# Key weights packed in 128-partition tiles and multiplied in 32x32 array tiles, with heads grouped by four

## The chip, the cores and the metric

The kernel runs on the 8 cores of one Trainium2 chip. All cores get the same weights; each works out 32 of the 256 tokens and they don't exchange anything. The metric is the device time of the slowest core in microseconds. An execution's time is given beside the span, which is the time from the first to the last instruction on a core.

## What is computed

One layer of an encoder over 256 tokens of width 2048, cut to what matters here:

```
h = LN(x)
[qa|ka|va|qd|kd|vd] = h @ w_in            # 12 dilated heads (128 wide), 4 differential heads
dilated head:      rope on the first 32 of 128 dims of q and k; softmax over a mask of three windows
differential head: q and k are two maps of 64 dims, rope on the first 16 of each;
                   A = softmax(q1 k1) - lam * softmax(q2 k2); A @ v
h = LN(alpha*h + headwise_rms(heads) @ w_out)
h = LN(alpha*h + PEER(h))                 # top 16 of 128x128 experts per head: gathered rows of peer_u, peer_v
```

So each head has 32 rotated dims (a differential head 2 x 16) and 96 unrotated ones (2 x 48). 16 heads have 16 x 96 unrotated key columns.

## The kernel before, in words

The keys of the unrotated dims are never computed. For each head the scores of the own 32 tokens are q (W_k^T h^T) = (q W_k^T) h^T: `weights_of_queries` multiplies the queries with the key weights, which gives 32 x 2048 "weights of the queries" per head, `turn_weights` transposes them, and `scores` multiplies them with all 256 tokens (`hT`). hT and the turned weights are kept as a high and a low part, and three products are added. The rotated 32 dims go the usual way: keys for all tokens (`rotated_keys`), rope, and one product more at the end of `scores`.

A batch i (0 to 3) holds four heads, one of each group of 32 partitions: heads i, 4+i, 8+i, 12+i. The fourth is differential. Its second map is in a place of its own: a fifth product per chunk c (L1124), a fifth turn (`qw_map`, `qwT_map`), and a fifth batch of scores (i = PER) at the end that holds the second maps of all four differential heads. `maps_T` and `add_maps` bring the two maps together after the transposes of the probabilities.

**Ring.** Weights come through a ring of 12 slots of 1 MB, [128, 2048] f32, loaded by SP in one order: 4 tiles of rotated key weights, 8 of query weights (heads' pair 0), 8 tiles of unrotated key weights, one per head, of 96 partitions (768 KB), again 8 query tiles and 8 key tiles for pair 1, then 16 of w_v, 16 of w_out, 16 of w_query. SP waits before tile t until PE has used tile t - 12 (`wait_used`, semaphore `w_used`). Behind them come 64 gathers of 1 MB on GpSimd's queue (peer_u, peer_v), into the slots and other free room.

**Key product (L1116, L1124).** For each chunk c of 512 columns, four matmuls with a stationary operand of 96 x 32 write to the four groups of 32 partitions of one PSUM bank, one per head, and one more for the second map. The banks alternate (QW_BANKS 0 and 1, bank 2 for the map), and ACT and DVE copy each chunk out (`qw_out`, L527, L772) while PE does the next. Then PE turns a chunk (four 128x128 transposes, L996), ACT writes the high part (L537), DVE the low part (L778).

**Order on PE.** It is written out by hand: weights 0, turn 0, weights 1, most of scores 0, turn 1, rest of scores 0, scores 1 with the second pair's queries (L1063) between its steps, weights 2 woven with the last steps of scores 1, and so on; scores(PER) and scores(3) come last. Then z = P h (`weigh_tokens`, L1223 to L1231) for 16 column blocks d, and behind each `values` (L1258), which multiplies z with tile d of w_v and frees the slot. Then w_out (L990), LN, w_query (L1333), top-k, the gathers.

In a profile each f32 matmul stands as two records and two weight loads, the ones on fp32r data as one.

## Time and profile before

| | |
|---|---|
| median of 3 runs | 504.04 us (503.28 to 506.62) |
| profiled execution, its own time | 506.62 us |
| span of the slowest core (core 1) | 506.6 us |
| spans of the 8 cores | 493.4 to 506.6 us |
| PE busy, weight loads | 306.8 us, 144.0 us |
| DVE, ACT, POOL busy | 182.7, 65.8, 101.3 us |
| bytes moved by DMA on the core | 155.41 MB, mean 307 GB/s |

The shares of busy time are averages over stages. The tables by slice and by window tell more: in each stretch, what DMA moved, its share, and the clock that PE was granted.

### The profile page before, as it was taken

The numbers are of one execution on the slowest core, as the hardware profiler recorded it, in microseconds if no ns is written. First come the engines' busy times: TensorE is split into PE (matmuls) and PEld (weight loads), VectorE is DVE, ScalarE is ACT, GpSimd is POOL, SyncE is SP. The second block draws the span as 40 slices with busy tenths as digits, with TensorE's granted clock in tenths as the row PEclk, the third lists the DMA queues.
The fourth block names the chain that finished last, engine by engine and source line by source line (L and its number), as shares of the span: only waits on it lengthen the run. The fifth ranks groups of instructions, "written<-read, shape, count | busy, mean of one in ns | idle before, by whom it ended". The sixth has DMA issues, their size and how long they took to land.

```text
span 506.6 us, 5397 instructions; the slowest of 8 cores (493.4 to 506.6 us)
## 1 busy us (share of the span) xinstructions
PE 306.8 (61%) x2288; PEld 144.0 (28%) x2288; DVE 182.7 (36%) x364; ACT 65.8 (13%) x151; POOL 101.3 (20%) x76
## 2 busy tenths in 40 slices
PE   7499968966869999999474642100000156666672
PEld 2268513833418877742021211000000000000000
DVE  1778613302124432220020600899999600000002
ACT  1334104200314232120000200100000000000000
POOL 0100000000000000000000073188888822310000
PEclk9999969985979999987758855555555555555556
DMA  7999999999999349999999999999999999999991
GB/s 179 361 340 332 230 237 327 331 223 219 280 342 334 130 146 331 336 340 329 339 352 343 347 325 338 326 347 349 337 340 335 342 330 347 347 334 332 333 415 67
DMA packets 22644, 155.41 MB, mean 307 GB/s; under 512 B 2518, under 2 KB 2774, under 8 KB 4054
## 3 DMA queue, kind: packets, MB, share of 16 engines
q1 hardware_dynamic: 12960, 87.30, 55.3%
q0 software_dynamic: 9216, 67.11, 38.4%
q10 hardware_dynamic: 444, 0.66, 0.5%
q8 instruction: 18, 0.29, 0.2%
q14 instruction: 6, 0.05, 0.0%
HBM read 154.80 MB, written 0.26 MB: 306 GB/s over the span
## 4 chain that ended last, share of the span: by engine, by line
DMA 33%; PE 31%; issue 13%; POOL 11%; another core or an unknown queue 7%; DVE 3%; ACT 1%; SPq 0%; POOLq 0%; DVEq 0%
DMA ring<-w_k 14%; POOL rows L457 10%; DMA rows<-peer_v,pick_row 10%; DMA ring<-w_query 7%; PE bank L990 4%; PE bank L1258 3%; DMA h<-x 3%; PE bank L1116 2%; PE bank L1151 2%; PE bank L1223 2%; PE bank L1042 2%; PE bank L1152 2%; PE bank L1153 2%; PE bank L1043 2%
## 5 line engine op out<-in xcount | busy, mean ns | idle before, releaser
L990 PE MATMUL bank<-rows,spread_coef 128*32 128x512 f32 x256 | 60.9, 1045 | 107.2 <-DMA rows<-peer_v,pick_row 107.2
L974 DVE CUSTOM_DVE_ANT_0 rows<-rows,x_rep 128x2048 f32<-128x2048 f32 x32 | 71.2, 2282 | 2.3 <-DMA rows<-peer_u,pick_row 2.3
L457 POOL DMA_INDIRECT rows<-peer_u,pick_row x32 | 46.3, 1447 | 58.3 <-DVE pick_row L949 50.2
L457 POOL DMA_INDIRECT rows<-peer_v,pick_row x32 | 50.6, 1580 | 34.2 <-PE bank L990 29.3
L990 PEld LDWEIGHTS bank<-rows,spread_coef 128*32 128x32 f32 x256 | 6.4, 139 | 162.4 <-DMA rows<-peer_v,pick_row 162.4
L886 DVE BATCH_NORM_STATS2 wide_stats<-bank 128x6 f32<-128x512 f32 x2 | 1.4, 698 | 127.1 <-PE bank L990 127.1
L443 POOL TENSOR_TENSOR rms<-rms,mhalf 128x4 f32<-128x4 f32 x1 | 1.0, 1017 | 200.0 <-DVE rms L878 200.0
L1116 PE MATMUL bank<-ring,qT_rest 96*32 96x512 f32 x128 | 33.2, 742 | 12.8 <-DMA ring<-w_k 12.8
L1333 PE MATMUL bank<-ring,h1T 128*32 128x256 f32 x256 | 24.5, 535 | 21.7 <-DMA ring<-w_query 14.1
L990 PE MATMUL bank<-ring,mixT 128*32 128x512 f32 x128 | 19.9, 770 | 6.5 <-DMA ring<-w_out 6.5
L1063 PE MATMUL bank<-ring,own_hT 128*32 128x256 f32 x256 | 16.9, 413 | 8.6 <-DMA ring<-w_q 8.6
L1151 PE MATMUL bank<-hT,qwT 128*128 128x256 f32 x64 | 20.2, 316 | 1.2 <-ACT qT_rest L514 0.7
L1124 PE MATMUL bank<-ring,qT_rest 96*32 96x512 f32 x32 | 20.2, 747 | 0.0
L1333 PEld LDWEIGHTS bank<-ring,h1T 128*32 128x32 f32 x256 | 9.2, 142 | 36.3 <-DMA ring<-w_query 20.6
L912 DVE MAX8 top_v<-key_s 128x8 f32<-128x128 f32 x4 | 1.0, 285 | 50.3 <-ACT key_s L615 50.3
L1152 PE MATMUL bank<-hT,qwT 128*128 128x256 f32 x64 | 18.6, 291 | 0.0
L1153 PE MATMUL bank<-hT,qwT 128*128 128x256 f32 x64 | 18.6, 291 | 0.0
L1258 PE MATMUL bank<-ring,zT 128*32 128x128 f32 x512 | 17.2, 275 | 0.6 <-ACT zT L594 0.6
L772 DVE COPY qw<-bank 128x512 f32<-128x512 f32 x8 | 5.5, 691 | 32.9 <-PE bank L1116 32.9
L1004 PE MATMUL bank<-emb_row,one_row 1*128 1x512 f32 x16 | 13.2, 970 | 3.5 <-DMA emb_row<-emb_gb 3.5
L1151 PEld LDWEIGHTS bank<-hT,qwT 128*128 128x128 f32 x64 | 12.7, 198 | 8.8 <-issue 6.7
L1116 PEld LDWEIGHTS bank<-ring,qT_rest 96*32 96x32 f32 x128 | 6.1, 127 | 30.8 <-DMA ring<-w_k 20.2
(196 smaller groups left out, 457.6 us busy)
## 6 DMA issues: line engine op xcount, KB each, us to landing
ring<-w_q SPq DMA_DIRECT2D x16, 1024.0 KB, 29.3
ring<-w_v SPq DMA_DIRECT2D x16, 1024.0 KB, 27.3
ring<-w_out SPq DMA_DIRECT2D x16, 1024.0 KB, 13.8
ring<-w_query SPq DMA_DIRECT2D x16, 1024.0 KB, 31.7
ring<-w_k SPq DMA_DIRECT2D x16, 768.0 KB, 27.3
ring<-w_k_rot SPq DMA_DIRECT2D x4, 1024.0 KB, 17.6
h<-x SPq DMA_DIRECT2D x4, 512.0 KB, 11.3
keysT<-keys_t SPq DMA_DIRECT2D x1, 1024.0 KB, 17.8
```

Of the source, the lines that this page charges most:

```text
L457: nc.gpsimd.indirect_dma_start(rows[g % ROW_SLOTS][:], None, peer_u if g < PICKS else peer_v, bass.IndirectOffsetOnAxis(pick_row[:, k:k + ...
L974: nc.vector.tensor_tensor_reduce(u_rows[:], u_rows[:], x_rep[:], 1.0, 0.0, ALU.mult, ALU.add, pre[:, k:k + 1]).then_inc(dotted, 1)
L990: ins = nc.tensor.matmul(out_bank[n * OWN:(n + 1) * OWN, :], stationary, tile[:, n * W:(n + 1) * W], start=start, stop=stop)
L1004: nc.tensor.matmul(bank[in_bank][:], one_row[:], emb_rows[part][:, q * 512:(q + 1) * 512], start=True, stop=True).then_inc(mark, 1)
L1063: ins = nc.tensor.matmul(bank[Q_BANK][n * OWN:(n + 1) * OWN, 0:PAIR * DH], own_hT[:, kt, :], slot(query_tile(pair, kt))[:, c:c + PAIR * DH ...
L1116: ins = nc.tensor.matmul(bank[QW_BANKS[c % 2]][n * OWN:(n + 1) * OWN, :], qT_rest[:, 0, i % PAIR, n * OWN:(n + 1) * OWN], slot(first + n)[ ...
L1124: ins = nc.tensor.matmul(bank[QW_MAP_BANK][c * OWN:(c + 1) * OWN, :], qT_rest[:, 1, i % PAIR, r_diff], slot(first + N - 1)[0:REST, columns ...
L1151: nc.tensor.matmul(score_bank(i), w_high, high, start=(kt == 0), stop=False)
L1152: nc.tensor.matmul(score_bank(i), w_high, low, start=False, stop=False)
L1153: nc.tensor.matmul(score_bank(i), w_low, high, start=False, stop=False)
L1258: ins = nc.tensor.matmul(bank[b][n * OWN:(n + 1) * OWN, 0:DH], zT[:, kt, i * P + n * OWN:i * P + (n + 1) * OWN], slot(V0 + kt)[:, c:c + DH ...
L1333: ins = nc.tensor.matmul(bank[QUERY_BANK[u]][n * OWN:(n + 1) * OWN, 0:2 * P], h1T[:, i, n_of * OWN:(n_of + 1) * OWN], slot(tile)[:, c:c + ...
```

## The change

- Heads are grouped by four, differential heads first (group 0), then three groups of four dilated heads. w_q, w_k, w_v, w_out and the rotated weights are reordered on the host to match.
- A head's 96 unrotated dims are three blocks of 32. The 12 blocks of a group go into three tiles of 128 partitions (`row_group`, `tile_of`): head n's blocks lie in the three groups of 32 rows other than n. In the turned queries, the group n of rows of head n holds the rotated part (the weights for it are in place in w_q). So 12 tiles of 1 MB take the place of 16 of 768 KB.
- `weights_of_queries(b)` multiplies each block by itself, in array tiles of 32 x 32. In each of four steps, row group r writes chunk c = (r - step) % 4, which has its own PSUM bank (QW_BANKS 0 to 3); the blocks of a head are added up in the bank over the steps. PE waits after each step for the end of the step (`qw_stepped`). The evictions start when all four steps are done.
- There are five batches: 0 and 1 are the first and the second map of the differential heads (two of three blocks each, on the same key tiles), 2 to 4 the groups of dilated heads. The second map is subtracted by DVE in `weigh(1)`, before the probabilities are transposed; `qw_map`, `maps_T`, `add_maps`, the copies to `probsT` are gone.
- The turned weights have two buffers (`qwT_even`, `qwT_odd`), two PSUM banks for turns, and the turns of batch b+1 stand between the steps of scores b where the order allows it.
- The queries are split with rows 0 to 63 on ACT and 64 to 127 on DVE; `spread` puts the rotated part on a block diagonal, so that one matmul per batch adds all four heads' rotated scores. The first batch waits for `k_copied`.

```diff
-        return eng.dma_start(slot(tile)[0:source.shape[0], :], source).then_inc(w_in[tile % SLOTS], 16)
+        return eng.dma_start(slot(tile)[:], source).then_inc(w_in[tile % SLOTS], 16)
...
+def row_group(n, block):
+    return block + (block >= n)
+def tile_of(n, r):
+    return n - (n > r)
...
+    def blocks_of(b):
+        return {0: (0, 1), 1: (1, 2)}.get(b, (0, 1, 2))
...
+            def weights_of_queries(b):
+                pe.wait_ge(q_rest_copied, pair_of(b) + 1)
+                for t in range(KEY_TILES):
+                    wait_tile(pe, key_tile(b, t))
+                if b == 0:
+                    pe.wait_ge(k_copied, 2)
+                else:
+                    pe.wait_ge(qw_act, b * N // 2)
+                    pe.wait_ge(qw_dve, b * N // 2)
+                left = {(n, c): len(blocks_of(b)) for n in range(N) for c in range(N)}
+                for step in range(N):
+                    if step > 0:
+                        pe.wait_ge(qw_stepped, b * (N - 1) + step)
                     for r in range(N):
+                        rows_r, c = slice(r * BLOCK, (r + 1) * BLOCK), (r - step) % N
+                        for n in range(N):
+                            if r not in [row_group(n, block) for block in blocks_of(b)]:
+                                continue
+                            first = left[n, c] == len(blocks_of(b))
+                            left[n, c] -= 1
+                            ins = nc.tensor.matmul(
+                                bank[QW_BANKS[c]][n * OWN:(n + 1) * OWN, :],
+                                qT_rest[rows_r, place_of(b), n * OWN:(n + 1) * OWN],
+                                slot(key_tile(b, tile_of(n, r)))[rows_r, c * W:(c + 1) * W],
+                                start=first, stop=left[n, c] == 0)
+                    if step < N - 1:
+                        ins.then_inc(qw_stepped, 1)
+                if b == 0:
                     ins.then_inc(qw_done, 1)
+                else:
+                    ins.then_inc(w_used, KEY_TILES)
...
+            def qw_out(b):                                  # ACT; DVE's has c = 1, 3
+                wait_weighted(act, b)
+                act.wait_ge(qw_turned, b * N)
                 for c in range(0, N, 2):
+                    nc.scalar.copy(qw[:, c * W:(c + 1) * W], bank[QW_BANKS[c]][:]).then_inc(qw_act, 1)
...
+            def turn_weights(b, c):
+                pe.wait_ge(qw_dve if c % 2 else qw_act, b * N // 2 + c // 2 + 1)
+                if b * N + c >= 2:
+                    pe.wait_ge(qwT_lo, b * N + c - 1)
+                elif c == 1:
+                    pe.wait_ge(q_rot_copied, 1)
+                turn_wide(wide_turn_bank(b, c), qw[:, c * W:(c + 1) * W]).then_inc(qw_turned, 1)
...
             weights_of_queries(0)
             turn_rotated_queries(0)
+            for c in range(N):
+                turn_weights(0, c)
+            weights_of_queries(1)
+            scores(0, lambda kt: turn_weights(1, kt // PER) if kt % PER == PER - 1 else None)
+            weights_of_queries(2)
+            scores(1, lambda kt: turn_weights(2, kt // PER) if kt % PER == PER - 1 else None)
+            scores(2, lambda kt: queries(1, kt // 2) if kt % 2 == 0 else None)
+            turn_queries(1)
+            weights_of_queries(3)
+            turn_rotated_queries(1)
+            for c in range(N):
+                turn_weights(3, c)
+            scores(3, last=KT // 2)
+            weights_of_queries(4)
+            scores(3, lambda kt: turn_weights(4, kt // 2 - N) if kt % 2 else None, first=KT // 2)
+            scores(4, turn_first_probs)
```

## Rows read from the trace of the kernel before

**Rows 1.** The page, 40 slices of core 1: DMA share in tenths, GB/s.

```profile
DMA  7999999999999349999999999999999999999991
GB/s 179 361 340 332 230 237 327 331 223 219 280 342 334 130 146 331 336 340 329 339 352 343 347 325 338 326 347 349 337 340 335 342 330 347 347 334 332 333 415 67
```

**Rows 2.** Spans of three cores.

```profile
core 1: 506.6 us, clock 0.727
core 2: 497.8 us, clock 0.709
...
core 7: 503.1 us, clock 0.722
```

**Rows 3.** Windows, cores 1 and 2: length, engines' busy time, PE clock, DMA share, GB/s.

```profile
50.00:80.00 30.00, 24.59 (x210) 11.60 (x209) 12.06 (x42) 5.05 (x12) 0.00 (x0) 0.83 1.02 233
80.00:104.00 24.00, 21.24 (x195) 14.53 (x197) 8.40 (x16) 7.07 (x15) 0.00 (x0) 1.00 1.01 336
104.00:134.00 30.00, 19.14 (x150) 9.32 (x142) 3.22 (x19) 2.14 (x6) 0.00 (x0) 0.77 1.02 221
134.00:168.00 34.00, 29.49 (x214) 19.40 (x208) 11.55 (x24) 10.52 (x24) 0.00 (x0) 0.90 0.99 337
168.00:185.00 17.00, 15.77 (x172) 13.69 (x171) 7.54 (x21) 5.28 (x13) 0.00 (x0) 1.00 0.19 48
...
134.00:168.00 34.00, 32.80 (x282) 27.05 (x276) 13.91 (x37) 10.13 (x25) 0.00 (x0) 0.96 0.90 312
168.00:185.00 17.00, 17.00 (x263) 12.35 (x260) 4.74 (x11) 4.43 (x11) 0.00 (x0) 1.00 0.90 286
```

**Rows 4.** SP's queue, core 1: who was waited for, total us, times, longest.

```profile
SPq L331 <- PE bank L1258: 59.0, 15, 28.3
```

**Rows 5.** Line L1258 on cores 1, 2, 7: ns min/median/max, first and last start.

```profile
L1258 PE MATMUL bank<-ring,zT x512: 269/273/297, 182.1 to 219.4; 128*32 128x128 f32 x171
...
L1258 PE MATMUL bank<-ring,zT x512: 268/273/298, 167.1 to 204.3; 128*32 128x128 f32 x171
...
L1258 PE MATMUL bank<-ring,zT x512: 269/273/297, 174.9 to 212.2; 128*32 128x128 f32 x171
```

**Rows 6.** Timeline of PE, core 1: start, us, line, operation, records.

```profile
53.51 7.11 PE L1063 MATMUL bank<-ring,own_hT 128*32 128x256 f32 x128
...
89.59 0.39 PE L1151 MATMUL bank<-hT,qwT 128*128 128x256 f32 x1
...
93.88 0.28 PE L1153 MATMUL bank<-hT,qwT 128*128 128x256 f32 x1
...
94.44 1.91 PE L996 MATMUL bank<-cst,qw 128*128 128x128 f32 x16
...
103.30 1.93 PE L1063 MATMUL bank<-ring,own_hT 128*32 128x256 f32 x32
```

**Rows 7.** Chain that ended last, core 1: start, us, what.

```profile
86.97 0.87 PE bank L1116 x8
...
105.30 41.15 DMA ring<-w_k
...
150.13 1.71 PE bank L1116 x8
...
176.28 0.42 DVE probs L784
...
182.10 1.08 PE bank L1258 x32
```

**Rows 8.** Timeline of DVE, core 1.

```profile
61.64 0.19 DVE L667 TENSOR_TENSOR q_rope_tmp<-q_rot,cst 96x32 f32<-96x32 f32 x1
...
63.96 1.29 DVE L809 COPY kT<-bank 128x512 f32<-128x512 f32 x2
75.13 0.69 DVE L772 COPY qw<-bank 128x512 f32<-128x512 f32 x1 [9.89 <-PE bank L1116]
```

**Rows 9.** Window of core 1, columns as in rows 3.

```profile
70.00:75.00 5.00, 3.55 (x19) 0.89 (x23) 0.00 (x0) 0.59 (x1) 0.00 (x0) 0.50 1.03 246
```

More of the change, by code:

```diff
@@ L129, in shape_constants @@
     c[part // OWN, C_CHUNKT + part] = 1.0
-    c[:, C_SCALE] = np.where(part < DIFF_ROW, DH ** -0.5, DIFF_DQ ** -0.5)
     return c
@@ new lines, in turn_weights, with scores @@
+            def turn_weights(b, c):
[5 more added lines that the diff above has]
+                turn_wide(wide_turn_bank(b, c), qw[:, c * W:(c + 1) * W]).then_inc(qw_turned, 1)
+            def scores(b, between=None, first=0, last=KT):
+                if first == 0 and 1 <= b < BATCHES - 1:
+                    pe.wait_ge(maxed, b)
@@ L1146, in scores @@
                 for kt in range(first, last):
[L1147 to L1149 removed]
+                    if kt % PER == 0:
+                        pe.wait_ge(qwT_lo, b * N + kt // PER + 1)
+                    w_high, w_low = (qwT(b)[:, part, kt, :] for part in range(2))
                     high, low = (hT[:, kt, part, :] for part in range(2))
[L1151 removed]
```

577 lines of the change are left out of this document (257 added, 320 removed).

## The prediction

> **What bounds the kernel now.** I read the slices of the page first [rows 1]: the DMA engines are at 9 tenths nearly everywhere, but the bytes they move are not even. Two stretches run at 219 to 237 GB/s with the engines full, and one dip has them empty. The windows put times to this on core 1 [rows 3]: 50 to 80 us and 104 to 134 us run at 233 and 221 GB/s at a share of 1.02, the neighbours at 336 and 337. These are the two stretches in which the 96-partition key tiles (w_k) are loaded. In 168 to 185 us the share is 0.19.
>
> The dip is explained by SP's waits [rows 4]: SP waits 59.0 us in total for the values product (L1258), 28.3 us at once. All 12 slots of the ring hold value tiles and none comes free until that product starts. Its first matmul is at 182.1 us on core 1, 167.1 on core 2, 174.9 on core 7 [rows 5]; the spans of these cores are 506.6, 497.8 and 503.1 [rows 2]. The difference is 324.5, 330.7 and 328.2 us: **from its first value matmul a core needs 325 to 331 us, whenever that is**, since from there to the last rows DMA is full again [rows 1]. So the change is worth what it does to that moment, as long as DMA doesn't itself come later.
>
> Profiled execution: 506.62 us, equal to the span; the median of the runs is 504.04, 2.6 lower. What the measurement tells from no change is 1%, 5 us.
>
> **DMA side.** Bytes of w_k stay: 16 tiles of 96 rows or 12 of 128 rows are both 12.58 MB. At the mean of 233 and 221 that takes 55.4 us, at 336.5 it takes 37.4: **18.0 us less**, if the rate goes with the 128-partition shape, which is that of every load at 336 here [rows 3]. The Trainium skill, DMA: Bandwidth & Descriptors, section on why a DMA increments its semaphore by 16, says a 128- and a 96-partition tile both spread over 16 engines; by that alone the rate would stay and this term be nothing. The trace agrees on the engines (share 1.02) and not on the rate, so I go by the rows.
>
> On core 1 the ring is now full at about 167.5 us (share 0.99 up to 168 [rows 3]); it would be at 149.5. The idle after it is 17 x 0.81 = 13.8 us on core 1; on core 2 it is 34 x 0.10 + 17 x 0.10 = 5.1 us [rows 3]. Spans less 18.0 and less the idle are the floor that DMA sets: 474.8 on core 1, 474.7 on core 2.
>
> **PE side.** The first four slices move 12.67 x (0.179 + 0.361 + 0.340 + 0.332) = 15.4 MB [rows 1], which is x, twelve tiles of 1.05 MB and the small tables: DMA reaches the key tiles at about 50 us. At 3.1 us each the first three are there at 60 to 62, and PE isn't held by them: the path is PE's own order. I follow core 1 from the end of the first queries, 53.51 + 7.11 = 60.6 us [rows 6].
>
> Prices. A score step of three matmuls: twelve steps from 89.59 to 94.00 (the last matmul of 36 starts at 93.88), 0.367 us each, 5.9 for sixteen [rows 6]. Four transposes: a quarter of 1.91, 0.48 [rows 6]. Where they or query tiles are put between scores I add 0.25, an estimate: the first matmul after a change of shape lasts 0.39 instead of 0.28 [rows 6], at both ends of the insertion. A query tile: 1.93 / 2 = 0.97 [rows 6]. An eviction of 128x512: 0.69 on DVE [rows 8], ACT's taken as 0.6.
>
> The new thing is the multiplication in 32x32 tiles. Now eight records, four matmuls side by side on four column groups, take 0.87 us at full clock and 1.71 at half [rows 7]. A step after the change has twelve matmuls (eight in the two differential batches) on different array tiles, then a semaphore on which PE waits for itself. Bound below: all side by side, 0.87 plus the end of the last and the semaphore, about 1.0. Bound above: row groups take turns, 3 x 0.87 and the same, 2.8. Between these, instruction issue: 32 records of the values product take 1.08 us [rows 7], 0.034 each, so 24 need 0.8 if all wait for it; 1.7. I take 1.25 (1.15 for eight), nearest to side by side, because four column groups overlap completely in rows 7. The Trainium skill, TensorE: Matmul & The Clock Gate, section on packing small matmuls, measures a 16-tile pack at 10.6 times one tile's rate, spaced about 4 ns per tile; my estimate from that is near 1.0 per step. It speaks for the overlap; no row here shows row groups at work.
>
> The chain on core 1, in order:
> - Queries split and scaled (five small instructions on ACT and on DVE, 1.3 together; DVE then waits for both), twelve rotation steps (1.9; now they begin at 61.64 and are followed, after two more small ones, by the copy at 63.96 [rows 8]), three spreads (0.5, as three of 0.19), kT copies (1.3 [rows 8]): new is that the first batch waits for these copies, which were hidden under DMA. 5.4, to 66.0.
> - Batch 0 weights. PE has been nearly idle for 5 us; at 70 to 75 us now its granted clock is 0.50 [rows 9], half of 2.4 GHz. Three steps at 2.1 and one at 1.2: 7.5.
> - Turning batch 0 in the open: evictions start only when the whole batch is done, behind ACT's copy of the rotated queries; then four turns in two banks, each second waiting for ACT's high and DVE's low part: 4.8.
> - Batch 1 weights 4.6; scores 0 with four turns 8.9; batch 2 weights 5.0; scores 1 with turns 8.9; wait for the maximum 1.0.
> - Scores 2 with the eight query tiles: 5.9 + 7.8 and changes of shape: 14.4. Splitting and turning them 1.5.
> - Batch 3 weights 5.0, turns in the open 4.5, half its scores 3.1, batch 4 weights 5.0, the other half with turns 5.8.
> - Scores 4 with the transposes of the probabilities 7.3; last softmax to first value matmul 5.6 (now 176.28 to 182.10 [rows 7], less the adding of maps).
>
> Sum 98.3: the first value matmul at 158.9. Hand-offs always cost more than they look; I add 2: **161**. That the weights product itself gets dearer (20 steps, 25 us, for 16 sets of five matmuls, about 17.4 at full clock) is inside this.
>
> DMA's order inside: the tiles 24 to 29 need slots that batches 1 and 2 free at about 83 and 97 us, DMA reaches tile 27 at 50 + 15 x 3.1 = 96: a bubble of 2 to 4 us, covered, since DMA afterwards waits for the values product anyhow. What becomes late next is exactly that: idle 161 + 1.5 - 149.5 = 13 us on core 1.
>
> Edits of no cost: gain_h doubled (64 KB, one load), mask over all rows, one rotated matmul for four at the end of a batch, the removed copies and additions of maps on DVE and ACT (they run beside PE's scores and its first z products); w_v and w_out only reorder their columns and rows. Where that cover were gone the ACT and DVE work would cost or save a few evictions of 0.69.
>
> **Sum.** Core 1: 161 + 324.5 = 485.5. Core 2's first weights matmul is 1.3 us earlier: 159.7 + 330.7 = 490.4. Core 7 is 0.6 later: 161.6 + 328.2 = 489.8. Core 1 is the slowest now because its last key tile, asked for at 105.30 us, landed at 146.5 [rows 7]; the last key tiles are reached by DMA at 50 + 20 x 3.1 = 112 after the change and used at 135, so there is slack for a late one and the cores come together. 490 by the profiled execution; as the runs shown lie a little below it, I say **489**, 3% faster.
>
> **The rivals.**
> - Overlap fails (slower). Row groups take turns: steps of 2.0 (two row groups per column in batches 0 and 1) and 2.8. Eight steps more by 0.85 and twelve by 1.55 is 25 us: first value matmul at 186, span 514 to 517. It decides from a step of about 2.0, where the gain is gone. For it: nothing here shows tiles in rows; three row groups write to the same partitions of three PSUM banks. Against: column groups overlap in full. 0.12.
> - The chain is longer, by mechanisms of the same place: half clock not only in batch 0 but in the weights and open turns of batches 1, 3 and 4 (each about 4 dearer), or steps bound by issue (20 x 0.45 = 9). First value matmul at 170 to 174: 499 to 504, no change. For it: PE waits for itself four times a batch, and the clock fell after waits now [rows 9]. 0.13.
> - PE is quicker than I add up (steps of 1.0, no half clock, tighter hand-offs): DMA's floor with 1 or 2 of restart, 476 to 478. 0.12.
> - The key tiles don't load faster: the ring is full at 167.5, PE starts its chain at its own time unless it waits, floor 474.8 + 18.0: 493 to 497. This is what the rule on 16 engines above gives. 0.05.
> - My forecast, 480 to 498: 0.58.
>
> Range 476 to 508: it takes in all but the failed overlap (0.12) and edges of the others. Faster by over 1% (under 499): forecast, quick PE, slow tiles, 0.58 + 0.12 + 0.05 and a little of the long chain, 0.76. Within 1%: 0.11. Slower: 0.13.
>
> **What would show it.** DMA at 330 to 340 GB/s in all slices up to about 95 us, no 220 left; weights steps of 1.25 us at clock 1.00; first value matmul between 157 and 165 us on all cores, within 3 us of each other; DMA idle of some 10 us before it; from there 325 to 331 us. Wrong if steps near 2.8 appear, if PE still waits for w_k, or if the time from the first value matmul changes.

## The result and the profile after

The changed kernel takes 498.46 us (median of 5 runs, 496.95 to 506.4), the kernel before 505.53 in the same comparison (5 runs, 503.28 to 508.71). The ratio is 0.9842, 95% interval 0.9811 to 0.9873: 8.0 us faster by the ratio and 7.1 by the medians, where 15 were forecast. That is clear of no change, under 2%, and about half of what was promised. Ratios here and below leave executions out in which one die ran at a lower clock, medians hold all of them.

The slices of the page after, core 1, with what is busy in tenths and GB/s (to be read against [rows 1]):

```profile
PEclk9999965799999999977575755555555555555555
DMA  8999999957999399999999999999999999999990
GB/s 191 291 342 340 345 336 317 332 215 227 322 333 375 89 331 319 330 346 332 353 345 344 331 318 346 346 345 340 344 333 327 342 346 341 346 348 316 330 388 26
```

Slices 5 and 6 moved 230 and 237 GB/s before and move 345 and 336 now: the slow key tiles are gone. But slices 9 and 10 (99 to 124 us) are low again, and now their DMA share is low as well, 5 and 7 tenths: engines that wait, not engines that are slow. The dip before the values product is still there, one slice (89) instead of two. Windows of core 1 (length, busy time of the engines, PE clock, DMA share, GB/s):

```profile
60.00:65.00 5.00, 3.62 (x51) 2.15 (x44) 2.76 (x16) 1.01 (x6) 0.00 (x0) 0.81 1.00 346
65.00:70.00 5.00, 2.98 (x30) 0.95 (x36) 2.47 (x11) 0.25 (x1) 0.00 (x0) 0.72 1.01 349
70.00:80.00 10.00, 8.06 (x60) 2.62 (x45) 2.03 (x4) 2.63 (x5) 0.00 (x0) 0.50 1.00 315
80.00:90.00 10.00, 9.62 (x73) 2.29 (x73) 2.03 (x3) 1.17 (x2) 0.00 (x0) 0.50 0.94 317
90.00:95.00 5.00, 5.00 (x37) 5.00 (x34) 1.98 (x3) 1.66 (x3) 0.00 (x0) 0.76 0.85 272
95.00:100.00 5.00, 5.00 (x59) 4.02 (x57) 1.95 (x3) 1.76 (x3) 0.00 (x0) 1.00 0.94 393
100.00:105.00 5.00, 4.51 (x92) 1.60 (x81) 1.62 (x5) 1.35 (x4) 0.00 (x0) 1.00 0.02 8
105.00:110.00 5.00, 5.00 (x45) 5.00 (x44) 2.35 (x5) 1.54 (x4) 0.00 (x0) 1.00 0.87 352
110.00:115.00 5.00, 3.25 (x33) 2.54 (x34) 2.48 (x7) 1.74 (x4) 0.00 (x0) 1.00 0.68 280
115.00:120.00 5.00, 5.00 (x61) 3.15 (x54) 0.47 (x1) 0.00 (x0) 0.00 (x0) 1.00 0.61 177
120.00:155.00 35.00, 31.39 (x403) 19.18 (x402) 11.47 (x29) 8.67 (x19) 0.00 (x0) 1.00 1.00 336
155.00:160.00 5.00, 5.00 (x45) 5.00 (x44) 2.88 (x8) 2.68 (x8) 0.00 (x0) 1.00 1.00 416
160.00:170.00 10.00, 8.93 (x108) 7.88 (x108) 3.31 (x10) 3.12 (x9) 0.00 (x0) 1.00 0.10 14
```

Two things stand here. The granted clock is 0.50, that is 1.2 of 2.4 GHz, from 70 to 90 us. And DMA idles twice: 10.8 us between 80 and 120 (length times one minus share, added up) and 9.0 in 160 to 170. Of the first, 5.2 us (95 to 105) are SP waiting for slots that only the last matmul of batch 2's key product frees, and 3.6 us (110 to 120) are SP waiting for the second pair's query tiles to be used. Span less both is 494.9 - 19.8 = 475.1, near the floor of 474.8 that the prediction worked out for this core.

PE's timeline on core 1 over the same stretch (start, us, line, records, idle before and its releaser; L1154 is the key product in array tiles, L1032 the turns):

```profile
55.00 7.77 PE L1097 MATMUL bank<-ring,own_hT 128*32 128x256 f32 x128
64.14 0.59 PE L1107 MATMUL bank<-cst,q_rest 128*128 128x128 f32 x3 [1.38 <-DVE q_rest L777]
64.56 1.23 PE L1128 MATMUL bank<-cst,k_rows 128*128 128x128 f32 x8
67.71 7.73 PE L1154 MATMUL bank<-ring,qT_rest 32*32 32x512 f32 x64 [1.93 <-DVE kT L860]
75.37 0.90 PE L1116 MATMUL bank<-cst,q_rot 128*128 128x128 f32 x3
77.33 1.97 PE L1032 MATMUL bank<-cst,qw 128*128 128x128 f32 x8 [1.06 <-ACT qw L566]
79.94 1.94 PE L1032 MATMUL bank<-cst,qw 128*128 128x128 f32 x8 [0.64 <-DVE qwT_even L830]
81.81 8.21 PE L1154 MATMUL bank<-ring,qT_rest 32*32 32x512 f32 x64
...
99.15 1.11 PE L1154 MATMUL bank<-ring,qT_rest 32*32 32x512 f32 x24
100.43 1.12 PE L1154 MATMUL bank<-ring,qT_rest 32*32 32x512 f32 x24 [0.17 <-PE bank L1154]
```

PE idles 1.38 us for the split queries and 1.93 us for the copies of the rotated keys (`k_copied`, the wait that the change adds). Batch 0 begins at a granted clock of 0.81 and is at 0.50 after its first 0.7 us; from there both batches of the differential heads run at half clock, 7.73 and 8.21 us for 64 records, and the turns between them as well: 1.97 for eight transposes. On this core the clock comes back only in the scores of batch 0, at about 92 us. Batch 0 is at half clock on all eight cores (7.03 to 8.20 us). Batch 1 takes 8.21 us on cores 1, 2 and 4; on the other five the clock is back before its middle, and it takes 5.4 to 5.6. At full clock a step of 24 records begins every 1.28 us: 1.12 of work and 0.16 to 0.17 in which PE waits for itself.

Where the end is set, the first values product, on cores 0, 1, 2 and 7 (ns min/median/max, first and last start):

```profile
L1260 PE MATMUL bank<-ring,zT x512: 269/273/297, 158.3 to 195.7; 128*32 128x128 f32 x171
L1260 PE MATMUL bank<-ring,zT x512: 269/273/297, 166.5 to 204.0; 128*32 128x128 f32 x171
L1260 PE MATMUL bank<-ring,zT x512: 269/273/297, 161.9 to 199.4; 128*32 128x128 f32 x171
L1260 PE MATMUL bank<-ring,zT x512: 269/273/297, 161.0 to 198.5; 128*32 128x128 f32 x171
```

```profile
core 0: 485.1 us, clock 0.723
core 1: 494.9 us, clock 0.714
core 2: 491.5 us, clock 0.705
...
core 7: 491.0 us, clock 0.716
```

From there to the end is 326.8, 328.4, 329.6 and 330.0 us, inside 325 to 331 as before [rows 2, 5]; core 1, which needed 324.5 before, needs 328.4. Core 1 starts the values product 15.6 us earlier than before, core 2 5.2, core 7 13.9.

### The profile page after: what moved, and what is told of

It is laid out like the page before. It is cut to its first block, busy times and chain, and to the rows that moved or that the text cites. A ratio compares the mean times of both kernels' runs of the same rounds, so it can differ in the third digit from the quotient of the medians.

```text
span 494.9 us, 5865 instructions; the slowest of 8 cores (485.1 to 494.9 us)
## 1 busy us (share of the span) xinstructions
PE 303.5 (61%) x2512; PEld 143.5 (29%) x2512; DVE 183.6 (37%) x359; ACT 64.4 (13%) x151; POOL 100.1 (20%) x76
## 4 chain that ended last, share of the span: by engine, by line
PE 38%; DMA 26%; issue 16%; POOL 11%; DVE 6%; ACT 1%; another core or an unknown queue 1%; SPq 0%; POOLq 0%; DVEq 0%
DMA ring<-w_query 13%; POOL rows L491 10%; DMA rows<-peer_v,pick_row 10%; PE bank L1154 6%; PE bank L1097 3%; PE bank L1260 3%; DMA h<-x 3%; PE bank L1026 3%; PE bank L1183 2%; PE bank L1032 2%; PE bank L1235 2%; PE bank L1184 2%; PE bank L1185 2%; PE bank L1078 2%; PE bank L1080 2%
## 5 line engine op out<-in xcount | busy, mean ns | idle before, releaser
L491 POOL DMA_INDIRECT rows<-peer_u,pick_row x32 | 45.1, 1410 | 60.7 <-DVE pick_row L985 51.2
L1154 PE MATMUL bank<-ring,qT_rest 32*32 32x512 f32 x416 | 28.7, 730 | 4.6 <-DVE kT L860 1.9
L948 DVE MAX8 top_v<-key_s 128x8 f32<-128x128 f32 x4 | 1.0, 286 | 51.2 <-ACT key_s L647 51.2
L1183 PE MATMUL bank<-hT,qwT_even 128*128 128x256 f32 x48 | 15.7, 327 | 1.8 <-DVE neg_max L840 1.8
L1097 PE MATMUL bank<-ring,own_hT 128*32 128x256 f32 x256 | 16.3, 395 | 0.0
L1032 PE MATMUL bank<-cst,qw 128*128 128x128 f32 x80 | 13.5, 305 | 3.7 <-ACT qw L566 2.0
L1235 PE MATMUL bank<-probsT_parts,z_h 128*128 128x512 f32 (+2 forms) x38 | 15.6, 411 | 0.0
L1260 PEld LDWEIGHTS bank<-ring,zT 128*32 128x32 f32 x512 | 13.1, 109 | 5.4 <-issue 5.2
L1078 PE MATMUL bank<-w_hi,hT 128*128 128x512 f32 x32 | 14.2, 443 | 0.7 <-DVE hT L729 0.7
L885 DVE TENSOR_TENSOR z_h<-h,z_h 128x256 fp32r<-128x256 f32 x16 | 6.5, 424 | 21.1 <-ACT z_h L607 21.1
```

What stands on the lines that cost most here:

```text
L491: nc.gpsimd.indirect_dma_start(rows[g % ROW_SLOTS][:], None, peer_u if g < PICKS else peer_v, bass.IndirectOffsetOnAxis(pick_row[:, k:k + ...
L1032: ins = nc.tensor.transpose(out_bank[:, i * P:(i + 1) * P], src[:, i * P:(i + 1) * P], ident)
L1078: nc.tensor.matmul(bank[b][:], high, w_high, start=(kt == 0), stop=False)
L1097: ins = nc.tensor.matmul(bank[Q_BANK][n * OWN:(n + 1) * OWN, 0:PAIR * DH], own_hT[:, kt, :], slot(query_tile(pair, kt))[:, c:c + PAIR * DH ...
L1154: ins = nc.tensor.matmul(bank[QW_BANKS[c]][n * OWN:(n + 1) * OWN, :], qT_rest[rows_r, place_of(b), n * OWN:(n + 1) * OWN], slot(key_tile(b ...
L1183: nc.tensor.matmul(score_bank(b), w_high, high, start=(kt == 0), stop=False)
```

## The experiments

Two theories were to be told apart. **A:** the missing gain is PE's clock: the new wait for `k_copied`, small in itself, drops the clock over two batches, and the slowest core is one that gets it back late. **B:** it is something else: the array tiles are dear (steps with waits of PE for itself), or DMA's bubbles of 10.8 us hold the end, or the faster key tiles never were worth 15 us. All kernels below are the changed kernel with one edit, unless said otherwise, and "values product" is the time of its first matmul.

### PE kept busy

```diff
+            def keep_busy(to, count):
+                for kt in range(count):
+                    nc.tensor.matmul(bank[to][:, 0:S], hT[:, kt % KT, 0, 0:P], hT[:, kt % KT, 0, :], start=True, stop=True)
+            keep_busy(0, 12)          # before turn_queries(0)
+            keep_busy(0, 16)          # before weights_of_queries(0)
...
             turn_rotated_queries(0)
             for c in range(N):
+                keep_busy(4, 6 if c % 2 == 0 else 2)
                 turn_weights(0, c)
```

> The changed kernel with matmuls added whose results are thrown away (128x256, into banks that are overwritten later) in PE's three waits at the start of its chain: 12 while the queries are split, 16 before the weights of batch 0, 16 spread over the open turns of batch 0. Clock theory (part of the missing gain is the half clock in batches 0 and 1, which comes from PE being idle there): batch 0 takes 5 us instead of 7.5 to 8.2, batch 1 about 4.7 instead of 5.6 to 8.2, the first value matmul comes 3 to 7 us earlier, at 153 to 160 us by core, and the time falls by 4 to 6 us. Rival (the 32x32 products themselves do not hold the clock, whatever PE did before them): granted clock still 0.50 in batch 0, the time within 1.5 us of the changed kernel. Rival (the time no longer hangs on the first value matmul, because DMA's own end of filling bounds it): the matmul comes earlier and the time does not move.

Measured: 488.91 us (488.08 to 490.35), ratio 0.9671 (0.9635 to 0.9707). 44 matmuls more, whose results nobody reads, and 17 us less than the kernel before, 8.6 less than the change by itself (the two ratios differ by 0.0171, times 506; so below). PE's timeline on core 1:

```profile
65.66 2.15 PE L1125 MATMUL bank<-hT 128*128 128x256 f32 x16
68.02 4.73 PE L1160 MATMUL bank<-ring,qT_rest 32*32 32x512 f32 x64 [0.21 <-DVE kT L860]
...
77.14 0.60 PE L1032 MATMUL bank<-cst,qw 128*128 128x128 f32 x4
77.67 2.31 PE L1160 MATMUL bank<-ring,qT_rest 32*32 32x512 f32 x32
```

The key product begins at the same time, 68.02 for 67.71, since the wait for the copies is still there; but it takes 4.73 for 7.73 us, and batch 1 begins at 77.7 for 81.8. The granted clock is 1.00 on all cores from 60 to 100 us, and the values product starts at 151.7 to 159.5. This is the cleanest test of A: no wait was taken away, only filled. The gain is larger than the 4 to 6 us expected. It is that of three filled gaps together, the split of the queries, `k_copied` and the open turns, and doesn't say what each is worth.

### Without the wait for the copied keys

```diff
-                if b == 0:
-                    pe.wait_ge(k_copied, 2)
-                else:
+                if b > 0:
```

> The changed kernel without the wait for k_copied in front of batch 0's weights (the transposes of the rotated queries still wait for it). In the trace that wait costs 1.9 us of idle PE. If the time follows the first value matmul, it falls by up to 1.9 us, or by 3 to 5 if the clock also holds up because PE idles less; if evictions wait for the rotated queries' transposes anyway, by under 1. DMA rival: no change.

Measured: 488.90 us (487.31 to 493.31), ratio 0.9698 (0.9644 to 0.9752). The wait is 1.9 us of idle; without it 7.3 us are gained (0.0144 of 506), more than the 3 to 5 expected. On core 0 the timeline shows it at full clock, with nothing idle ahead:

```profile
60.90 4.74 PE L1152 MATMUL bank<-ring,qT_rest 32*32 32x512 f32 x64
65.57 0.55 PE L1116 MATMUL bank<-cst,q_rot 128*128 128x128 f32 x3
67.17 1.09 PE L1032 MATMUL bank<-cst,qw 128*128 128x128 f32 x8 [1.06 <-ACT qw L566]
69.32 1.23 PE L1032 MATMUL bank<-cst,qw 128*128 128x128 f32 x8 [1.06 <-DVE qwT_even L830]
70.47 4.74 PE L1152 MATMUL bank<-ring,qT_rest 32*32 32x512 f32 x64
```

Core 1 is the exception that supports the reading. There one key tile came 0.83 us late, and the clock fell in the open turns after the batch (0.61 in 70 to 80 us, 0.70 in 80 to 90), and batch 1 took 8.21 us there for 4.74 on core 0; it is this core that has the latest values product, 159.7, where the others have 150.1 to 154.0, and the longest span, 485.2.

### Less work on PE's chain

```diff
-                    nc.tensor.matmul(score_bank(b), w_low, high, start=False, stop=False)
```

It leaves out the third of the three products of the scores.

> The changed kernel with the third product of each score step (low part of the turned weights by high part of hT) left out: 80 matmuls of 0.12 us less on PE's chain, 9.6 us, and nothing changed on DMA; the scores lose that part. Theory that the span is the first value matmul plus 326 to 331 us as long as DMA has filled the ring before it: first value matmul 9 to 10 us earlier (149 to 157 by core) and the time lower by 7 to 9.6 us, less only where a core reaches DMA's floor (ring full at about 149.5 us without bubbles). Rival that DMA is already the bound: time lower by under 3 us, DMA share near 1.00 up to the first value matmul.

Measured: 489.85 us (488.23 to 502.85), ratio 0.9677 (0.9632 to 0.9722). 9.6 us of PE work less gave 8.3 us less than the change (0.0165 of 506), though the wait and the half clock stayed: 0.50 on all cores from 70 to 80 us and 0.50 to 0.59 from 80 to 90, 8.20 us for the key product of batch 0 on core 1. The values product starts at 153.1 to 159.3. So the end is set by PE's chain, wherever in it the time is saved.

### The kernel before with full key tiles

Here the edit is made in the kernel before: the 96 rows of each key tile are followed by 32 rows of zeros that are loaded and never multiplied.

```diff
-        "w_k": a(k_rest.transpose(2, 1, 3, 0).reshape(HEADS, REST, D)),
+        "w_k": a(np.concatenate([k_rest.transpose(2, 1, 3, 0).reshape(HEADS, REST, D), np.zeros((HEADS, P - REST, D), np.float32)], axis=1)),
```

> The kernel before with its 16 unrotated key tiles padded by 32 rows of zeros, so that each is loaded as 128 partitions (1 MB) instead of 96 (768 KB); PE still reads 96. One third more bytes of key weights: 16.8 MB for 12.6. Theory that the rate goes with the number of partitions: 330 to 340 GB/s in the two stretches that ran at 221 and 233, 50 us for them instead of 55, and the kernel 4 to 6 us faster than before although it moves 4.2 MB more. Rival that the rate of these stretches comes from something else (their place in time, all cores reading the same weights): still 220 to 235 GB/s, 74 us for them, and the kernel 15 to 20 us slower.

Measured: 496.73 us (496.21 to 497.67), ratio 0.983 (0.9799 to 0.9861). Windows of core 1:

```profile
50.00:80.00 30.00, 25.25 (x229) 13.62 (x230) 14.47 (x46) 6.93 (x17) 0.00 (x0) 0.89 1.00 341
104.00:134.00 30.00, 22.45 (x168) 10.38 (x163) 7.68 (x26) 6.67 (x16) 0.00 (x0) 0.98 1.00 334
```

341 and 334 GB/s where [rows 3] have 233 and 221. **4.2 MB more are moved, and the kernel is as much faster as by the whole change** (8.6 us by the ratio, 8.0 for the change). A full tile of 1 MB takes 3.1 us, one of 768 KB took 3.5.

### The changed kernel with the key tiles loaded in two parts

```diff
+        if is_key(tile):
+            eng.dma_start(slot(tile)[96:P, :], source[96:P, :]).then_inc(w_in[tile % SLOTS], 16)
+            return eng.dma_start(slot(tile)[0:96, :], source[0:96, :]).then_inc(w_in[tile % SLOTS], 16)
```

> The changed kernel with each of its 12 key tiles loaded by two DMAs, rows 96 to 127 and rows 0 to 95. All of the change on PE, ACT and DVE stays; only the shape of the loads is undone. Theory A (the slow rate belongs to loads of 96 partitions): the 96-row part moves at 221 to 233 GB/s as in the kernel before and the 32-row part at no more than that, so the key tiles take 55 us or more where they take 37 now; DMA is full until 165 to 170 us, there is no idle time before the values product, and the time is 495 to 503 us on a slowest core that DMA sets, no better and perhaps a little worse than the changed kernel. Then the half-clock chain of the changed kernel costs nothing by itself, since DMA is as late. Theory B (the rate is one of how the w_k array lies in memory or of how many engines the queue reaches, not of the partitions in a load): 335 to 350 GB/s as now, and the time of the changed kernel within 3 us.

Measured: 503.82 us (500.67 to 505.21, 10 runs), ratio 0.9939 (0.9905 to 0.9973). The slices of core 1:

```profile
DMA  7999999999999999999999999999999999999991
GB/s 179 358 336 335 225 231 289 330 257 225 229 358 337 309 300 340 338 342 344 343 339 333 342 340 337 342 336 337 336 338 335 341 338 342 338 337 319 346 350 47
```

The same bytes, the same multiplication, and 225 to 257 GB/s again. PE waits for the key tiles, and on half clock afterwards:

```profile
70.65 8.21 PE L1160 MATMUL bank<-ring,qT_rest 32*32 32x512 f32 x64 [8.08 <-DMA ring<-w_k]
85.22 8.21 PE L1160 MATMUL bank<-ring,qT_rest 32*32 32x512 f32 x64
```

The values product starts at 167.4 to 171.7, the spans are 496.0 to 501.6: theory A of the expectation. What it had wrong is what sets the end: not DMA at its floor but still the values product, 171.7 on core 5 and 329.9 us from there to the longest span, with about 3 us of idle DMA before it (share 0.38 in 170 to 175 us). So of the change, what PE, ACT and DVE do differently is worth 3.1 us while the loads are slow, and the loads 5 to 9, depending on from which side they are taken. In this run PE waited for key tiles, so the 3.1 us are not the price of the multiplication by itself.

### A weaker filler, and the order of the second half

Fewer thrown-away matmuls (10 before `turn_queries(0)`, 6 before the first and third open turn), and no wait for `k_copied`:

> e2 (the changed kernel without the wait for k_copied) with a few thrown-away matmuls: 10 while the queries are split and 6 each before the first and third open turn of batch 0. In e2's profile seven cores ran their first batches at full clock and core 1 (clock 0.87 and 0.88, first value matmul 159.7 against 150 to 154) did not. Clock theory: all eight cores at 1.00 from 60 to 104 us, first value matmul within 3 us of each other apart from their start, slowest core 2 to 4 us earlier than in e2, time 485 to 488. Rival (e2's gain is the wait itself and no more clock is to be had): 488 to 490, as e2.

Measured: 487.33 us (486.4 to 489.32), ratio 0.9633 (0.9578 to 0.9688), clock 1.00 on all cores from 60 to 100 us. The values product starts at 149.6 to 155.5: the one late core of the run without the wait is gone. By the medians it is 1.6 us less than that run; the intervals overlap.

Without the wait, and with the second half in another order, so that the turns of batch 3 stand between the last scores of batch 2 and those of batch 4 in the scores of batch 3 (ACT and DVE take their part of batches 2 and 3 in the matching order, which isn't shown here):

```diff
-            scores(2, lambda kt: queries(1, kt // 2) if kt % 2 == 0 else None)
+            scores(2, lambda kt: queries(1, kt) if kt < KT // 2 else None, last=KT - PER)
...
-            for c in range(N):
-                turn_weights(3, c)
-            scores(3, last=KT // 2)
+            scores(2, lambda kt: turn_weights(3, kt - (KT - PER)), first=KT - PER)
             weights_of_queries(4)
-            scores(3, lambda kt: turn_weights(4, kt // 2 - N) if kt % 2 else None, first=KT // 2)
+            scores(3, lambda kt: turn_weights(4, kt // PER) if kt % PER == PER - 1 else None)
```

> e2 with another order in the second half of the chain: the query tiles go between the first eight steps of scores 2, batch 3's weights come before the last four steps of scores 2, its turns between these, and batch 4's weights before scores 3 with all its turns between. It takes away the open turns of batch 3 (in the changed kernel 135.9 to 143.4 us less three quarters of a half of scores: about 4.5) and adds a wait for the maximum of batch 2 (about 0.8). Theory that the span is the first value matmul plus 327 to 330 until DMA's floor: 2 to 4 us less than e2, 485 to 487; cores whose first value matmul comes before 149 gain no more. Rival (DMA's filling already bounds): as e2.

Measured: 491.49 us (485.85 to 501.97), ratio 0.9651 (0.957 to 0.9732). That can't be told from the kernel without the wait, and the 485 to 487 expected were not met: seven cores reach the values product at 149.9 to 157.1, and core 7, at half clock in its early batches, at 160.7. What the order by itself is worth this run doesn't tell, since the clock of one core sets its time.

### All of it together

No wait for `k_copied`, the order of the second half as above, a filler before `turn_queries(0)` and one before the first open turn, and batch 1's key product between two open turns of batch 0, where it fills the time of the evictions:

```diff
+            keep_busy(0, 10)
...
             for c in range(N):
+                keep_busy(4, 6 if c == 0 else 0)
+                if c == 2:
+                    weights_of_queries(1)
                 turn_weights(0, c)
-            weights_of_queries(1)
```

> e5 and e6 together, and batch 1's weights put between the second and the third turn of batch 0, so that they cover the wait for the low part (about 1.5 us). PE's chain is shorter than in e2 by about 6 us: first value matmul 145 to 150. DMA's floor of the prediction (ring full at about 149.5 us on core 1 and 146 to 151 on others, spans 474.8) should now be the bound: slowest core 476 to 481, time 478 to 483, DMA share near 1.00 through 150 us with under 2 us of idle. If PE's chain is still the bound, the idle before the first value matmul stays at 5 us and the time at 484 or more.

Measured: 486.74 us (483.09 to 499.81, 7 runs), ratio 0.9586 (0.9538 to 0.9634). In its profiled execution (484.04) the values product starts at 147.8 to 154.0 and the spans are 475.4 to 482.0. The 478 to 483 us expected were missed by the median: DMA isn't the bound yet, on the slowest core, 5, its share is still 0.48 in 150 to 155 us, before the values product. This version beats both kernels, by 4.1% and by 2.6%. Whether it beats the kernel with the weaker filler (0.9633) these runs don't tell: the intervals overlap.

### What the array tiles cost

```diff
-                for step in range(N):
-                    if step > 0:
-                        pe.wait_ge(qw_stepped, b * (N - 1) + step)
...
+                for c in range(N):
+                    for n in range(N):
+                        ins = nc.tensor.matmul(
+                            bank[QW_BANKS[c]][n * OWN:(n + 1) * OWN, :],
+                            qT_rest[:, place_of(b), n * OWN:(n + 1) * OWN],
+                            slot(key_tile(b, n % KEY_TILES))[:, c * W:(c + 1) * W],
+                            start=True, stop=True)
```

Sixteen matmuls of 128 rows for the 32 or 48 of 32 rows, on four column groups as before the change; it multiplies blocks of other heads, which is not what is to be computed.

> The changed kernel with its key product as 128-row matmuls on four column groups: 16 for a batch instead of 48 (32) in array tiles of 32 x 32, no steps and no waits of PE for itself; what it multiplies is not the keys' blocks, so the weights of the queries are wrong. At full clock a batch takes 4 x 0.87 = 3.5 us instead of 5.1 (batches 2 to 4). Theory that the 32x32 product costs little more: first value matmul 5 to 8 us earlier in all (1.6 us for each of three batches, somewhat more at half clock in batches 0 and 1). Clock: if the low clock of batches 0 and 1 comes from the waits before, batch 0 still starts at 0.50 and takes about 7; if it comes from array tiles of 32 rows being a light load, batch 0 holds or regains 1.00 and batch 1 is at 1.00 on all cores.

Measured: 483.73 us (483.26 and 484.2), ratio 0.9549 (0.9483 to 0.9615). PE on core 1, and the granted clock beside it:

```profile
65.01 5.34 PE L1145 MATMUL bank<-ring,qT_rest 128*32 128x512 f32 x32 [2.17 <-DVE kT L860]
...
75.19 3.64 PE L1145 MATMUL bank<-ring,qT_rest 128*32 128x512 f32 x32
```

```profile
60.00:65.00 5.00, 1.47 (x15) 1.20 (x12) 4.35 (x22) 1.26 (x6) 0.00 (x0) 1.00 0.99 352
65.00:70.00 5.00, 4.99 (x32) 1.57 (x32) 0.00 (x0) 0.00 (x0) 0.00 (x0) 0.66 1.01 338
70.00:75.00 5.00, 2.89 (x23) 1.98 (x19) 2.58 (x4) 2.83 (x6) 0.00 (x0) 1.00 1.02 338
```

The wait for `k_copied` is there, 2.17 us, and longer than in the changed kernel. But the 128-row matmuls have the clock back at 1.00 within the batch, on all eight cores (5.26 to 5.34 us for batch 0). The array tiles had it back within batch 0 on none. At half clock at the start of batch 1, they took 8.21 us for it on three cores of eight in the changed kernel and on all eight in the runs with shorter scores and with the loads in two parts. So the change has a second part in this, for which the prediction had no term: the work that follows the idle time. The same without the wait:

> The kernel with 128-row matmuls in place of the 32x32 array tiles (it leaves out which block belongs to which head, so it multiplies other rows than the change does), and also without the first batch's wait for the copies of the rotated keys. Against the changed kernel without that wait (488.9 us) it has only the array tiles less: 3.64 us a batch for 5.1, five batches, 7 us, of which all lies on the path to the first values product. Theory A (path to the first values product sets the time until the DMA floor at a span of 475 is met): first values matmul at 145 to 148 us, time 480 to 483 us. Theory B (DMA already sets it at 484, where the 128-row kernel with the wait stood): no change from 483.7 within 1 us, though the first values product comes earlier.

Measured: 481.94 us (481.39 to 496.27), ratio 0.9518 (0.9457 to 0.9579). The values product starts at 145.3 to 149.7, the spans are 474.6 to 479.8, and DMA's share stays at 0.97 or more on core 1 up to 175 us: the ring is never full. It is theory A of the expectation: 7.0 us below the change without the wait by the medians, 9.1 by the ratios. By the traces a batch takes 3.64 us for 4.74 (the first two) or 4.96 (the others), not for the 5.1 of the expectation, so five batches make 6.2 us of it; the rest fits the core that was at half clock in the run without the wait, but isn't shown. Core 4 is at a span of 479.8 with DMA full all the time, so this version is at what DMA allows, and that is not 475 on every core. Against the same kernel with the wait it is 1.8 by the medians, 1.6 by the ratios, no more than the 2.17 us of the wait itself. From the first query product to the first values product it is 97.2 us with the wait and 94.7 without on cores that waited for no tile (cores 6 and 7). Where the clock comes back within the batch, a wait costs little more than it lasts.

And with the wait for the copied keys kept, and waits of PE for itself between the four chunks, as the changed kernel has them between its steps:

```diff
                 for c in range(N):
+                    if c > 0:
+                        pe.wait_ge(qw_stepped, b * (N - 1) + c)
...
+                    if c < N - 1:
+                        ins.then_inc(qw_stepped, 1)
```

> The kernel with 128-row matmuls on four column groups in place of the array tiles (it multiplies blocks of other heads), the first batch's wait for the copied keys kept, and PE now also waits for itself three times a batch, between the chunks, as the changed kernel does between its steps. It tells apart what holds the granted clock at 0.50 after the idle time. Theory A (the small tiles do it): the clock is back at 1.00 within the first batch as without these waits, batch 0 takes 5.5 to 6.5 us, batch 1 3.64 + 3 x 0.17 = 4.1, the whole is 15 waits of 0.17 = 2.5 us slower than the same without them: 485 to 487. Theory B (the waits between the steps do it): batch 0 takes 7.5 us and batch 1 as long, the turns between them 1.9 for eight transposes, at 0.50 from 65 to 85 us on most cores, and the time is 8 to 10 us above 483.7: 491 to 494.

Measured: 489.56 us (489.02 to 490.91), ratio 0.9641 (0.9595 to 0.9687), between the two theories. PE on core 1:

```profile
62.30 6.04 PE L1147 MATMUL bank<-ring,qT_rest 128*32 128x512 f32 x32 [2.17 <-DVE kT L860]
...
73.64 5.50 PE L1147 MATMUL bank<-ring,qT_rest 128*32 128x512 f32 x32
87.18 4.53 PE L1147 MATMUL bank<-ring,qT_rest 128*32 128x512 f32 x32
```

On the clock theory A is right: batch 0 takes 6.04 us, and the turns after it 1.09 for eight, at full clock; so it is on all eight cores (5.92 to 6.08 us). The array tiles are what holds it down, not the waits between the steps. Whether it is the size of the tiles or that the eight of a step take half of the 16 places of the array, no run separates. But the waits have a share: on cores 1, 5 and 7 the clock falls once more before batch 1 (5.50 us, 0.83 from 70 to 80 on core 1). And they cost more than expected by themselves, 4.53 for 3.64 us in a batch at full clock, 0.30 each for the 0.17 of idle that stands before a step in the trace: five batches are 4.5 of the 5.8 us above the kernel without them. So of the 1.3 us a batch by which the changed kernel's product of twelve matmuls a step is longer than the 128-row one (4.96 for 3.64), 0.9 are waits and 0.4 tiles.

### How the rate goes with the rows

The kernel before with 64 of the 96 rows of each key tile loaded and multiplied:

```diff
-        "w_k": a(k_rest.transpose(2, 1, 3, 0).reshape(HEADS, REST, D)),
+        "w_k": a(k_rest.transpose(2, 1, 3, 0).reshape(HEADS, REST, D)[:, 0:64, :]),
```

> The kernel before with only 64 of the 96 rows of each key tile loaded and multiplied (a third of the unrotated key dims is left out). Only the rate at which the key tiles arrive is read. Theory A (the rate goes with the number of partitions that a load reaches, 336 at 128 and 227 at 96 don't lie on a line through nothing, but by the nearest line it would be lower at 64): 110 to 170 GB/s while key tiles are loaded, so that 64 rows take as long as 96. Theory B (96 is an odd number of partitions for 16 engines, 64 is not): 320 to 345 GB/s, key tiles of 512 KB every 1.55 us.

Measured in one run (497.67 us, the kernel before 507.0): slices 5 and 6 of the page's core 1 move 193 and 210 GB/s, slices 9 and 10 move 195 and 204, all at a share of 9 tenths or more:

```profile
GB/s 231 357 344 329 193 210 395 269 195 204 364 341 232 240 313 341 339 341 345 345 343 328 329 340 343 341 345 326 341 331 337 341 343 338 335 345 335 330 323 32
```

Neither theory: 200 GB/s for 64 rows, 227 for 96, 336 for 128. By tile that is 2.6, 3.5 and 3.1 us. 96 is not an odd number out, fewer rows are slower, and 96 rows take longer than 128. The Trainium skill has a rule for this in SBUF — State Buffer, section Door 1: The DMA port swizzle: the rate depends on how many of 16 ports the partitions reach, and the first 64 partitions lie on eight of them, 96 on all. By that count alone 96 rows would load as fast as 128, which the 227 against 336 GB/s here contradict, and 64 at half of that, 168 for the 200 measured. My estimate from the same section, by the fullest port: the eight ports with most rows hold eight rows each whether 64, 96 or 128 are loaded, so all three take the same 3.1 us, which makes 168, 252 and 336 GB/s. The trace agrees on that order and not on the sizes, so the mechanism stays open.

## Why the prediction was half right

**Held.** The loads: 345 and 336 GB/s in the slices of the key tiles where 336 was taken, shown by undoing them (229 in 50 to 80 us on core 1) and by doing them alone (341). The tail: 326.6 to 330.0 us on all cores, though not core by core: on core 1 324.5 was taken and 328.4 came. The step of twelve matmuls: 1.28 us for 1.25; row groups do overlap. The floor: 475.1 for 474.8 on core 1. Batch 0 took 7.73 us for 7.5, which is luck: it was forecast to begin at half clock and end at full, and it began at 0.81 and ended at half; on cores 4 to 7 it took 8.20.

**The chain, the step that failed.** The prediction had core 1's values product at 161; it was 166.5. Term by term:

| step | forecast, us | measured, us | difference |
|---|---|---|---|
| end of the first queries | at 60.6 | at 62.8 | +2.2 |
| to the first key product | 5.4 | 4.9 | -0.5 |
| batch 0 weights | 7.5 | 7.7 | +0.2 |
| open turns | 4.8 | 6.4 | +1.6 |
| batch 1 weights | 4.6 | 8.2 | +3.6 |
| the rest, with the 2 us for hand-offs | 78.1 | 76.5 | -1.6 |

The failed term is "batch 1 weights 4.6", with the open turns before it: it was priced at full clock, and at full clock the prices are right (4.7 and 4.8 on core 0 of the run without the wait). The 2.2 us at the start are another matter: the query product began 1.5 us late (55.0 for 53.5; the second slice of the page moved 291 GB/s for 361) and ran its last part at a granted clock of 0.81, 7.77 us for 7.11. What made these two isn't shown. The prediction let the clock come back inside batch 0 ("three steps at 2.1 and one at 1.2"), as 128-row matmuls do in the rows128 run. Array tiles didn't: on core 1 the clock stayed at 0.50 over 64 records, the turns and 64 more. The rival "longer chain" named half clock in batches 1, 3 and 4; of these it came in batch 1 alone (on core 1 batches 2 to 4 ran at 1.00), and what it gave, 499 to 504, is nearer to 498.5 than the 489 forecast. That the new wait was priced as idle time alone was the mistake behind it: taking away its 1.9 us gave 7.3, and filling it together with the two gaps beside it gave 8.6.

The Trainium skill, TensorE: Matmul & The Clock Gate, section Part 1: The HAM clock gate, says that a gate passes half of the clock's pulses or all of them, by how busy PE has been of late, and that this is activity releasing a throttle rather than a boost. The trace agrees on the two levels (0.50 and 1.00 in the windows, 8.20 against 4.73 us for the same 64 records) and has stretches at 0.81 beside them (60 to 65 us on core 1), and the filled wait of the first experiment bears out that idle PE is what costs.

**Cores don't come together.** Forecast: within 3 us. Measured: 158.3 to 166.5. Two things add up in it, the start of the chain (the first query product, L1097) and its length from there:

| core | start, us | length to the values product, us | clock in 80 to 90 us |
|---|---|---|---|
| 0 | 51.6 | 106.7 | 1.00 |
| 3 | 55.4 | 108.0 | 0.87 |
| 5, 6 | 51.5, 53.3 | 108.2, 108.2 | 0.98, 0.89 |
| 7 | 51.6 | 109.4 | 0.98 |
| 2 | 51.2 | 110.7 | 0.61 |
| 1 | 55.0 | 111.5 | 0.50 |
| 4 | 51.4 | 112.8 | 0.50 |

The clock sets the length nearly in order, and it is worth some 6 us between the first and the last. The start is worth 4 us, and it isn't a matter of the clock: with PE kept busy the clock is 1.00 on all cores and the lengths are 101.8 to 103.4, and still the values product comes at 151.7 to 159.5, as the starts are 49.9 to 56.1. Core 1 was last because it had both. The mean of the eight, 162.1, is near the forecast of 161.

**DMA's bubbles.** Forecast 2 to 4 us and covered, measured 10.8 on core 1 and covered: the chain was late, so slots came free late, and 9.0 us of idle were left before the values product all the same. With PE kept busy, no slice of the slowest core after the first is under 9 tenths until the dip before the values product: the bubbles were the late chain's, not a limit of their own.

**The sum.** Forecast 489, measured 498.5, 9.5 apart. 4.5 is the slowest core's span, 494.9 for 490.4. Here the forecast of cores 2 and 7 was good (491.5 for 490.4, 491.0 for 489.8), and core 1 alone was off, 494.9 for 485.5: 5.5 of it are the chain above and 3.9 the tail. What makes the tail differ by core and run (325.5 to 331.6 us over the changed kernel and its variants) is open. 2.1 is a misreading: the span was taken for the execution's own time. The device time lies 1.8 to 2.2 above the slowest span in every run here (496.95 for 494.9), so the profiled execution of before, with a span of 506.6, can't be the one of 506.62; the nearest on record is 508.71. Of the rest, 1.4 is what I took off for the runs that lay lower, and 1.5 is how far the profiled execution of after lies below its median. The same misreading hides a piece of the gain: between the two profiled executions the spans differ by 11.7 us, between the medians by 7.1, because the profiled one of after was the fastest of its five runs and that of before one of the slowest.

**The sign** was right, and so was its reason: the loads. That the multiplication in array tiles isn't what gains was in the prediction ("25 us for 17.4"), and the runs show it: 3.1 us from all that isn't the load, and 128-row matmuls in its place are quicker.

## What to carry to other kernels

Load tiles of all 128 partitions, if need be with zeros: 1 MB in 3.1 us beat 768 KB in 3.5. A wait that is put in front of TensorE is not priced by its idle time but by the clock after it: look which work follows, and whether it brings the clock back (128-row matmuls did within a batch on all cores; 32x32 tiles didn't within a batch on any, and not within two on three of eight). And with eight cores, read the start and the clock of each: the time is that of the core on which a late start and a late clock add up. Some thrown-away matmuls in such a gap were worth as much here as 9.6 us less work on the chain (8.6 and 8.3 us).

## What the hardware showed that was not expected

- Without a wait of 1.9 us the kernel took 7.3 us less, and 44 matmuls that compute nothing, put in three gaps, gave 8.6.
- The granted clock stayed at 0.50 for 13 us (core 0) to 27 us (core 4) while PE worked through array tiles, short transposes and array tiles again. With 128-row matmuls after a wait of 2.17 us it was 1.00 within the first batch, with and without waits between the chunks.
- A wait of PE for its own last matmul costs 0.30 us between 128-row matmuls (15 of them made 4.5).
- The rate of a load fell to 200 GB/s at 64 partitions and 227 at 96, from 336 at 128, with the DMA engines' share at 1.0 in all three.
- Twelve f32 matmuls on different array tiles take 1.12 us where four on four column groups take 0.87 [rows 7]: under a third more time for three times the matmuls, in three row groups.
